# Pairing the two products of a weight tile in a split-precision decoder layer

### What is the reference?

```python
def swiglu(x, w_up, w_down):
    g, u = jnp.split(x @ w_up, 2, axis=-1)
    return (jax.nn.silu(g) * u) @ w_down
...
        h = h + 0.5 * gt1[:, None] * swiglu(modulate(h, p['norm_ffn1'][l], sh1, sc1),
                                            p['w_ffn1_up'][l], p['w_ffn1_down'][l])
        conv_hist, s0, kv_bufs = states[l]
        y, nh, ns, nkv = mixer(modulate(h, p['norm_mix'][l], shm, scm), pos, conv_hist, s0, kv_bufs, p, l)
        h = h + gtm[:, None] * y
        h = h + 0.5 * gt2[:, None] * swiglu(modulate(h, p['norm_ffn2'][l], sh2, sc2),
                                            p['w_ffn2_up'][l], p['w_ffn2_down'][l])
```

### What does the change do?

In `panel`, `block` and `gate_sixths` the loop over the two parts of the activations moves inside the loop over tiles. Before, a group of matmuls goes through all tiles of `whi` with `xhi`, and a second group goes through the same tiles with `xlo`; after, each tile is multiplied with `xhi` and then at once with `xlo`. The third group (`wlo`) stays. In `gate_sixths` the points at which the generator hands over stay 8 matmuls apart.

```diff
--- before.py
+++ after.py
@@ -2035,10 +2035,10 @@
                 pe.wait_ge(hi_done, (s + 1).val())
                 tile = 0
                 for dst, xs, starts, ends in sums:
-                    for part in range(2):
-                        for k, x in enumerate(xs):
-                            mm(dst, whi[:, b, (tile + k) * P:(tile + k + 1) * P], x[part],
-                               start=starts and part == 0 and k == 0, stop=False)
+                    for k, (xh, xl) in enumerate(xs):
+                        w = whi[:, b, (tile + k) * P:(tile + k + 1) * P]
+                        mm(dst, w, xh, start=starts and k == 0, stop=False)
+                        mm(dst, w, xl, start=False, stop=False)
                     tile += len(xs)
 
                 pe.wait_ge(slot_done[r.slot(RAW)], (r.turn(RAW) + 1).val())
@@ -2203,9 +2203,11 @@
                 s, a, c = At(S_FF1 + b), At(A_BLK + BLK * b), At(S_FF1 + b).slot(SPLIT)
                 pe.wait_ge(hi_done, (s + 1).val())
 
-                def high(w, k, part):
-                    mm(to(a + w), whi[:, c, (QT * w + k) * P:(QT * w + k + 1) * P], xs[QT * ph + k][part],
-                       start=part == 0 and k == 0, stop=False)
+                def high(w, k):
+                    xh, xl = xs[QT * ph + k]
+                    tile = whi[:, c, (QT * w + k) * P:(QT * w + k + 1) * P]
+                    mm(to(a + w), tile, xh, start=k == 0, stop=False)
+                    mm(to(a + w), tile, xl, start=False, stop=False)
 
                 if b == 0:
                     for w in range(BLK):
@@ -2213,15 +2215,13 @@
                     for k in range(QT):
                         pe.wait_ge(x_lo, k + 2)
                         for w in range(BLK):
-                            for part in range(2):
-                                high(w, k, part)
+                            high(w, k)
                 else:
                     pe.wait_ge(x_lo, NB * (ph + 1))
                     for w in range(BLK):
                         fresh(a + w)
-                        for part in range(2):
-                            for k in range(QT):
-                                high(w, k, part)
+                        for k in range(QT):
+                            high(w, k)
                         if w == 0 and g is not None:
                             fold(g)
                 if between is not None:
@@ -2315,11 +2315,12 @@
                     r, b = r_gate(q), s.slot(SPLIT)
                     fresh(a)
                     pe.wait_ge(hi_done, (s + 1).val())
-                    for part in range(2):
-                        for k, x in enumerate(xs):
-                            mm(to(a), whi[:, b, k * P:(k + 1) * P], x[part], start=part == 0 and k == 0, stop=False)
-                            if k % 8 == 7:
-                                yield
+                    for k, (xh, xl) in enumerate(xs):
+                        w = whi[:, b, k * P:(k + 1) * P]
+                        mm(to(a), w, xh, start=k == 0, stop=False)
+                        mm(to(a), w, xl, start=False, stop=False)
+                        if k % 4 == 3:
+                            yield
                     pe.wait_ge(slot_done[r.slot(RAW)], (r.turn(RAW) + 1).val())
                     for k, (xh, _) in enumerate(xs):
                         last = mm(to(a), wlo[:, b, k * P:(k + 1) * P], xh, start=False, stop=k == KD - 1)
```

### What did one profiled run look like?

How to read it: one execution, slowest core, us unless ns; L and a number is a source line. 1 busy time by engine, 2 the same in 40 slices (tenths; PEclk the granted TensorE clock), 3 DMA queues, 4 the chain that set the end, 5 groups by cost and what they waited for, 6 DMA issues and landing times.

```text
span 2695.1 us, 49455 instructions
## 1 busy us (share of the span) xinstructions
PE 2632.7 (98%) x21449; PEld 2476.0 (92%) x21449; DVE 1409.7 (52%) x1795; ACT 1053.5 (39%) x1086; POOL 22.2 (1%) x49
## 2 busy tenths in 40 slices
PE   7999999999999999999999999999899999999998
PEld 4889999999999789999989999899899999999997
DVE  3554455444455766655556554375544455444455
ACT  4343333333344323644424444343433333333443
POOL 0000000000000000000010000000000000000000
PEclk9999999999999999999999999999999999999999
DMA  9987755677755886333376665766656555555453
GB/s 398 384 310 265 255 189 191 244 258 258 259 188 184 302 297 275 130 126 110 110 286 254 218 228 207 279 253 258 221 209 235 204 184 191 195 178 183 152 191 129
DMA packets 130575, 605.57 MB, mean 225 GB/s; under 512 B 10464, under 2 KB 10720, under 8 KB 84336
## 3 DMA queue, kind: packets, MB, share of 16 engines
q1 hardware_dynamic: 125584, 582.06, 60.4%
q0 software_dynamic: 4256, 20.59, 2.0%
q10 hardware_dynamic: 576, 0.56, 0.1%
HBM read 590.55 MB, written 12.62 MB: 224 GB/s over the span
## 4 chain that ended last, share of the span: by engine, by line
PE 91%; DVE 4%; DMA 2%; ACT 2%; issue 1%; SPq 0%; DVEq 0%; ACTq 0%; POOLq 0%
PE acc L2040 47%; PE acc L2048 23%; PE acc L2320 4%; PE mp L2118 4%; PE acc L2325 2%; PE acc L2207 2%; PE mp L2025 1%; DMA raw<-in_ada 1%; DVE wlo L1323 1%; ACT whi L872 1%; PE acc L2232 1%; PE mp L2386 1%; PE mp L2391 1%; DMA h<-in_x 0%; PE mp L2096 0%
## 5 line engine op out<-in xcount | busy, mean ns | idle before, releaser
L1323 DVE TENSOR_TENSOR wlo<-raw,whi 128x2048 fp32r<-128x2048 f32 (+2 forms) x429 | 893.3, 2082 | 760.4 <-ACT whi L872 760.2
L872 ACT ACTIVATE whi<-raw 128x2048 fp32r<-128x2048 f32 (+2 forms) x429 | 747.5, 1743 | 498.8 <-PE acc L2048 405.7
L2040 PEld LDWEIGHTS acc<-xhi,whi 128*128 128x128 f32 x3840 | 482.6, 189 | 51.0 <-issue 50.0
L2040 PE MATMUL acc<-xhi,whi 128*128 128x264 f32 x3840 | 515.5, 287 | 4.7 <-ACT whi L872 4.2
L2040 PE MATMUL acc<-xlo,whi 128*128 128x264 f32 x3840 | 503.2, 284 | 0.0
L2048 PE MATMUL acc<-xhi,wlo 128*128 128x264 f32 x3840 | 502.7, 284 | 0.0
L2040 PEld LDWEIGHTS acc<-xlo,whi 128*128 128x128 f32 x3840 | 480.2, 188 | 0.0
L2048 PEld LDWEIGHTS acc<-xhi,wlo 128*128 128x128 f32 x3840 | 479.7, 188 | 0.0
L2048 PE MATMUL acc<-uhi,wlo 128*128 128x264 f32 x1408 | 191.6, 284 | 0.0
L2040 PE MATMUL acc<-uhi,whi 128*128 128x264 f32 x1408 | 190.7, 283 | 0.0
L2040 PE MATMUL acc<-ulo,whi 128*128 128x264 f32 x1408 | 190.1, 283 | 0.0
(11 more groups left out here) (374 smaller groups left out, 1912.0 us busy)
## 6 DMA issues: line engine op xcount, KB each, us to landing
raw<-in_up SPq DMA_DIRECT2D x160, 1024.0 KB, 4.8
raw<-in_ada SPq DMA_DIRECT2D x144, 1024.0 KB, 7.7
raw<-in_down SPq DMA_DIRECT2D x128, 704.0 KB, 4.1
raw<-in_win SPq DMA_DIRECT2D x69, 1024.0 KB, 6.4
raw<-in_wgate SPq DMA_DIRECT2D x32, 1024.0 KB, 4.8
blk<-in_up SPq DMA_DIRECT2D x16, 1024.0 KB, 8.0
raw<-in_wout SPq DMA_DIRECT2D x16, 1024.0 KB, 5.0
raw<-in_wproj SPq DMA_DIRECT2D x24, 512.0 KB, 5.1
```

The costliest lines, as they stand in the source:

```text
L872: act.activation(whi[:, s.slot(SPLIT), 0:width], raw[:, r.slot(RAW), 0:width], ACT.Copy)\
L1323: v.tensor_tensor(wlo[:, s.slot(SPLIT), 0:width], raw[:, r.slot(RAW), 0:width], whi[:, s.slot(SPLIT), 0:width].bitcast(F32), ALU.subtract)\
L2040: mm(dst, whi[:, b, (tile + k) * P:(tile + k + 1) * P], x[part], start=starts and part == 0 and k == 0, stop=False)
```

### How long did it take before?

| | |
|---|---|
| time, median of 3 runs | 2695.48 us (2694.13 to 2696.97) |
| the profiled execution, its own time | 2696.97 us |
| its span in the trace | 2695.1 us |
| TensorE matmul busy | 2632.7 us (98%), 21,449 matmuls |
| TensorE weight load busy | 2476.0 us (92%), 21,449 loads |
| VectorE busy | 1409.7 us (52%) |
| ScalarE busy | 1053.5 us (39%) |
| DMA, mean | 225 GB/s |
| granted TensorE clock, mean | 0.991 of full speed |

### What was expected?

The prediction took TensorE, busy for 98% of the span, as the bound. It put 0 us saved and 1 us of a possible 16 us tax into a forecast of 2696.5 us, between 2689 and 2709.

### Faster or slower?

The edit cost 0.62% of the run time.

The changed kernel takes 2713.26 us (median of 4 runs, 2710.84 to 2714.22) against 2694.81 us before (4 runs, 2693.39 to 2696.97). The ratio is 1.0062, with a 95% interval of 1.005 to 1.0075: it is slower by 18.5 us. The profiled executions span 2710.8 and 2695.1 us, so the two traces hold 15.7 us of it.

What follows compares the result with a forecast made beforehand.

Steps and rivals of the forecast that it cites:

- What bounds the kernel: Where the change acts: TensorE busy 98% of the span, so only the matmul queue's start-to-start pace counts; waits 4.7 us.
- No load is dropped or becomes cheaper: Reordered matmuls sharing a weight tile: 21,449 loads for 21,449 matmuls, no load elided, 0 us saved.
- The pace of the paired order: Reordered matmuls: paired stretch at 121.9 ns lies between grouped panels at 120.6 and 122.5 ns; at most a small tax.
- The prediction's rival: All 12,384 reordered matmuls: paired order costs 1.3 ns more each, 16 us, giving 2711 us; slower by over 0.2% had chance 0.16.

### Why the prediction failed

**What bounds the kernel: right.** The prediction said that only the pace of the matmul queue counts, start to start. TensorE is busy for 98% of the span in both kernels, the waits for ScalarE ahead of panels are 4.7 and 4.5 us, and the loss is a longer distance between starts.

**No load is dropped or becomes cheaper: right.** The prediction gave no saving to two uses of one weight tile in a row. Loads and matmuls are 21,449 each after the change as before. With the even weight tiles used twice in a row in the old grouped order, and the activations left alone, the kernel took 2694.23 us against 2694.66 (ratio 1.0001, 0.9992 to 1.0011).

**The pace of the paired order: this step failed.** The prediction compared three stretches: 120.6 and 122.5 ns in two grouped panels and 121.9 ns in a stretch that was paired already. It saw that the paired one lies between the grouped ones, took that as a pace that doesn't change, and carried 1 us of a possible 16 us into the forecast of 2696.5 us (2689 to 2709). The grouped panel with 122.5 ns was not typical. Over the 240 panels of x in the trace before, the `xlo` group takes a median of 120.81 ns per matmul, from 120.75 to 121.0 between the 5th and 95th percentiles, and only 12 groups (5%) are above 121.5. The 122.5 ns group is one of the 12. In 11 of these the whole panel runs the same other course of distances, 122.2 ns on average, with the same start addresses as the rest. Against that spread, 121.9 ns was a real difference. The prediction's rival, the full 1.3 ns between 120.6 and 121.9 ns on all 12,384 reordered matmuls, gave 2711 us and was the forecast to make; measured was 2713.26 us, with 1.55 ns on the x panels (120.80 to 122.35) and 1.47 ns on the u panels (120.29 to 121.76). The chance of 0.16 for slower was too low, and the range ended 4 us short. The rival's number came from 26 matmuls of one stretch, and its reason, that the paired order as such has a price, does not hold either, as the last point below shows.

**The main cause.** The loss is 1.3 to 1.55 ns more from start to start of the reordered matmuls, and it comes from the activations, not from the weights. A matmul's distance from the one before depends on the addresses at which the activation tiles start, in the order in which they are streamed, and the pairing changed that order. Before, the start moved by 32 bytes modulo 256 with each matmul and the distance averaged 120.80 ns in panels of `x` and 120.29 in panels of `u`, the hidden activations. After, it stays and moves by 32 in turn in the x panels (122.35 ns), and moves by 192 and 96 in turn in the u panels (121.76 ns).

- Moving only these start addresses, by up to 224 bytes and to the paired kernel's sequence modulo 256, in the old grouped order cost 26.1 us (2717.93 against 2691.86 us), more than the pairing's 18.5, and in the u panels it gave the paired kernel's distances one by one, to 1 ns, and the same 3.896 us per panel.
- The repeated weight tile plays no part. Using each even weight tile twice in a row changed no mean of the x groups by more than 0.01 ns in three streams of activations: 120.80 and 120.79 ns in the old one, 123.04 and 123.03 with the paired starts, 123.60 and 123.60 with one start for all tiles.
- The paired order as such has no price. With one start address for all tiles, modulo 256, the paired kernel took 2706.19 us and the grouped one 2739.55. A grouped kernel that only alternates between `xhi` and `xlo` took 2706.94 us there, with 120.47 ns against the paired 120.45.

**What stays open.** The start modulo 256 is not the whole rule. In the x panels its sequence alone gave 123.04 ns where the paired kernel has 122.35, and with one start for all, jumping between two arrays 16,896 bytes apart saved 3.1 ns (123.60 to 120.47), while the same jump on top of steps of 32 bytes saved nothing (120.80 in both). Which further address bits count, and which part of the chip makes the matmul wait, no run here tells. The distance also depends on more than the last start: in the paired kernel with the high and low tiles placed side by side, the 32 starts of a panel step by 1056 bytes as in the kernel before, yet the distances averaged 121.42 ns and the old pattern came back only in the last eight. What puts a panel on one course or the other was not tried. Nor was the exact x stream of the paired kernel with the weights in another order.

The Trainium skill, in "TensorE: Matmul & The Clock Gate", section "Back-to-back issue gap", gives columns / 2.4 + 2.5 ns at the full clock as the gap of an isolated matmul, with no time for its weight load in it, which is 112.5 ns for 264 columns (an estimate by that page). The trace, where every matmul has its own weight load, has 120.8 ns before the change and from 120.3 to 123.6 ns on average over the runs, with a mean granted clock of 0.990 to 0.995; the measurement decides, and the spread by start address is where this change was lost.

### What carries over to other kernels?

In a kernel where one engine is busy for 98% of the time, a pace difference of 1% is worth a forecast, once it is multiplied by the number of instructions (12,384 x 1.3 ns = 16 us). But take the pace of each order from many panels and their spread before calling a difference local: here 95% of the groups lay within 0.7 ns of their median, and the row that hid the effect was one of the other 5%. Putting two matmuls with the same weights next to each other bought nothing here, so such a reordering should be judged by what it does to the order of the streamed operand's addresses, and a padding or another placement of that operand can be timed like any other change.

### What did the runs show of the hardware?

- For fp32r matmuls of 128x128 weights and 264 columns the distance between starts ranged from 120.3 to 123.6 ns in the mean, and from 116 to 133 ns at single positions of a panel (medians), by the start addresses of the streamed tiles and their order. Between grouped kernels that differ only in the addresses at which the tiles of panels and gates start it was 2691.86 against 2739.55 us, 1.7%.
- With starts that advance by 32 bytes modulo 256 the distances settle to 121, 120, 122, 121, 116, 119, 122, 126 ns and repeat, mostly to 1 ns, from panel to panel. They can take 24 to 32 matmuls to settle: 11 of the 240 x panels of the kernel before took that long and ran at 122.2 ns on average. With one start for all tiles, streamed from one array, the x panels have 123 to 124 ns nearly throughout, and 120.5 ns when two arrays alternate; with steps of 64 bytes (the `wlo` groups of the side-by-side layout) 121.7 ns.
- A weight tile that is used again right behind its first use is loaded again, and it costs the same: there are 21,449 loads for 21,449 matmuls either way, and the kernel took 2694.23 against 2694.66 us.
